# Two inverses in a chunked scan by repeated use of the second power, and evenly paced passes beside them

## The chip, the cores and the metric

The kernel runs as one program on the 8 NeuronCores of one Trainium2 chip. The metric is the device time in microseconds of the slowest core. Each core computes 256 of the 2048 prompt frames itself and, for the recurrent branch, scans all frames that come before its own; the 32 frames of the second request are computed on every core.

## What is computed

One layer of a streaming encoder. The part that matters here is the recurrent branch, a matrix state S per head that is updated token by token:

```python
def step(S, inp):
    r_t, w_t, k_t, v_t, kk_t, a_t = inp
    sa = jnp.einsum("bhvk,bhk->bhv", S, kk_t)
    S = (S * w_t[:, :, None, :]
         - sa[..., None] * (kk_t * a_t)[:, :, None, :]
         + v_t[..., None] * k_t[:, :, None, :])
    return S, jnp.einsum("bhvk,bhk->bhv", S, r_t)
```

There are 8 heads of 64 channels. The kernel computes the recurrence in chunks of 64 tokens, in which the update becomes products of 64x64 matrices and the inverse of a triangular 64x64 matrix per head and chunk.

## The kernel before

**Turns.** `build_rwkv` (line 1585) runs 17 turns: 16 of 128 prompt tokens (two chunks) and a last one of the 32 decode tokens (one chunk). Each engine has a function for a turn: `tensor_turn` (1162), `vector_turn` (1330), `scalar_turn` (1463) and `pool_turn` (1525). Engines wait for each other by counters: `p.done(mm, step, turn)` raises TensorE's, `v.wait(pe, ("L2", g), turn)` makes TensorE wait for VectorE's step L2 of group g. The lists `DVE_BODY`, `ACT_BODY`, `POOL_BODY` and `PE_BODY` (892 to 902) give the order in which each engine raises its steps. The 8 heads are two groups of four, g = 0 and 1; nearly every stage is done for both, one behind the other. `product` (1196) is one step: 8 matmuls of 64x64x64, two heads of a pair of head tiles by two chunks, each with its own quarter of the array. `turned` (1203) is a product with the identity, `chunk` (1210) a product of one chunk.

**The two inverses.** The triangular matrix is split in blocks of 8 tokens. The block diagonal part (AdT, Ad) has the eighth power zero, so its inverse is a product of (1 + N), (1 + N2) and (1 + N4). In the names of `tensor_turn`: N2 and L2 are the second power, turned and not; L4 the fourth power; X1 = 1 + AdT is made on GpSimd; X2 = X1 + L2 X1 and X3 = X2 + L4 X2 are made by a product on TensorE and an addition on VectorE. The part outside the blocks gives y and yt (its turned form), on which the same is done: Y2T and Y2, Y4T, Q1, Q2, Q3. Each product is read out of PSUM by a copy or an addition, some on VectorE (L2, X2, X3, y, Y2T, Q2, Q3), some on ScalarE (N2, L4, Bt, LV, yt, Y2, Y4T). In the trace the buffers share names: `wkv_power` is L2 or L4, Y2T or Y4T, `wkv_power_turned` is N2 or Y2, `wkv_sum` is X1, X2, Q1 or Q2, `wkv_XT` X3, `wkv_YT` y, `wkv_Y` yt, `wkv_QT` Q3, `wkv_RH` RH and `wkv_R` R2.

**After the inverses** each chunk goes through RH, R2, SA and the new state S (and in the turns that give output, O), lines 1296 to 1318.

**The work beside the scan.** A second stream of matmuls, part of the input projection and of the modulation, is laid between the stages (`BesideScan`, line 685). It has 52 blocks of `PASSES` = 24 passes. A pass is one 128x128 matmul over 288 or 400 columns (41 blocks, `wkv_front<-h_...`) or, in the last 11 blocks, which begin in turn 13, a pair of 64-column products with the modulation weights (`wkv_front<-w_raw,silu_c` and `proj_mixed,silu_c`). A turn has four quarters and up to one block in each. Quarter 0 is used in turns 10 to 13 alone, quarters 1 to 3 in turns 1 to 16. `go_on_beside` (1178) is called behind each stage; it counts the product steps done in the turn, finds the quarter by `QUARTERS` (912; `OWN_QUARTERS` in the turns with output), and says through which pass the block is to go:

```python
beside.products(pe, block, at if at <= BURST_AT[quarter] else PASSES - quarters[quarter] + steps_done[0])
```

So in quarters 1 to 3 the first call issues what the rest of the quarter's steps don't need at one pass a step: in turns without output 14, 18 and 10 passes at once, and then one pass for each step. In quarter 0 the first 8 steps have one pass each, the rest follows in a burst.

**What else stands on the queues.** Each engine does the elementwise front of the next turn between its steps (`front(...)`). On VectorE, `mix_beside(1)`, then `kk` and `kk_a` (the part "kkn", 1089) stand ahead of Q2, and `kap` (1094) between Q2 and Q3. `mix_beside` does work in the first two turns only, for the 5 blocks that are mixed with the row before. On ScalarE `take_beside` (824) copies a finished block out of PSUM, stores it, makes the high part of the next weights (`make_hi`, traced at line 735) and loads others; GpSimd then makes their low part (`w_lo`, traced at 740). GpSimd also makes k2, three operations (1030 to 1036). The modulation weights come by DMA into a ring of three tiles (`load_ada`, 795), a block of 24 passes uses three of them.

Of the kernel before, what the change touches and what calls it, by code (L numbers as in the profile page):

```python
# [882 lines left out]
def per_chunk(*steps):  # L883
# [11 lines left out]
            + ["sum", "mean", "oc", "var", "varm", "on", "yg", "yb", "yv", "yr"])  # L895
ACT_BODY = (per_group("Vp", "Kt") + per_group("N2") + per_group("L4") + per_group("Bt", "LV") + per_group("yt") + per_group("Y2") + per_group("Y4T")
            + [(s, c, g) for c in range(CH) for s, g in [("R2", 0), ("R2", 1)] + per_group("SA", "Oa")] + ["osq"])
POOL_BODY = per_group("X1") + per_group("Q1") + ["rstd"]
PE_BODY = (per_group("gb", "gl") + per_group("V", "KtT") + per_group("gk") + per_group("gbr", "gkr") + per_group("N2", "L2") + per_group("L4", "X2")
           + per_group("X3", "BtT", "LV") + per_group("y", "yt") + per_group("Y2T", "Y2") + per_group("Y4T", "Q2") + per_group("Q3")  # L900
           + [(s, c, g) for c in range(CH) for s, g in [("RH", 0), ("RH", 1), ("R2", 0), ("R2", 1)] + per_group("SA", "rS") + per_group("O", "S")]
# [9 lines left out]

QUARTERS = (14, 28, 38, 54)
OWN_QUARTERS = (18, 32, 42, 66)
BURST_AT = (8, 0, 0, 0)

# [15 lines left out]
class Rwkv:  # L931
# [230 lines left out]
    def tensor_turn(self, pe, turn, chunks=CH, beside=None):  # L1162
# [167 lines left out]
    def vector_turn(self, dve, turn, chunks=CH, beside=None):  # L1330
# [132 lines left out]
    def scalar_turn(self, act, turn, chunks=CH, beside=None):  # L1463
# [33 lines left out]
        front("g")
# [978 lines left out]
```

How the kernel before makes its waits and increments, by code:

```python
    def wait(self, eng, step, turn):  # L109
        if turn >= 1 and self.value[turn, step]:
            eng.wait_ge(self.sem, self.value[turn, step])
# [93 lines left out]
    def make_rows(self, pe, s):  # L205
        pe.wait_ge(self.loaded[s], 16)
        for q, rows in enumerate(QUARTER_ROWS):
            mm = pe.matmul(self.ps[0][rows, :], self.k.sil[:, :, s], self.w[:, s % self.NW, q * 512:(q + 1) * 512], start=(s == 0), stop=(s == KD - 1))
        self.rows_s.done(mm, "rows", s + 1)
# [6 lines left out]
    def turn(self, pe):  # L216
        pe.wait_ge(self.kept, 4)
        for j in range(16):
            mm = pe.transpose(self.ps[1][:, 2 * j:2 * j + 2], self.rows[:, j * P:(j + 1) * P], self.k.ident[0:2, 0:2])
        mm.then_inc(self.turned, 1)
# [91 lines left out]
        def load_x(eng, t):  # L312
            _, par, tok, n = tiles[t]
            xn_s.wait(eng, "xn", t - 1)
            if t - 2 >= OWN_TILE0:
                eng.wait_ge(raw_turned, t - 2 - OWN_TILE0 + 1)
            src = k.x_window[t * P:(t + 1) * P, :] if n == P else k.x_sample
            eng.dma_start(xt[0:n, par, :], src).then_inc(x_loaded[par], 16)
# [1 line left out]
        def load_w(eng, n):  # L320
            if n >= 2:
                eng.wait_ge(w_lo_made, n - 1)
            else:
                m.rows_s.wait(eng, "rows", m.NW)
            rt = MIXED[n][0]
            eng.dma_start(w_raw[:, n % 2], w_src[:, :, rt * P:(rt + 1) * P]).then_inc(w_loaded[n % 2], 16)
# [676 lines left out]
    def wait_rows(self, eng, turn):  # L1003
        eng.wait_ge(self.rows_loaded[turn % 2], 16 * ((turn + 1) // 2))
        if turn == LAST:
```

## Time and profile before

| | us |
|---|---|
| timed runs: median (lowest, highest) | 1472.33 (1471.89, 1573.94) |
| the profiled execution | 1470.23 |
| its span on the slowest core, core 1 | 1468.3 |
| the scan in it | from 290.66 to 1059 |
| TensorE busy in the span | 1307.8 (89%) |
| VectorE, ScalarE, GpSimd busy | 728.9, 512.0, 324.0 |

The span is from the first to the last instruction on a core. Busy time of TensorE is the union of its matmuls. Weight loads run beside the matmuls and are a row of their own (PEld). The clock is the mean granted clock of TensorE as a share of 2.4 GHz.

### The profile page before, as it was taken

The page shows a single profiled execution, that of the slowest core. Times are in us where ns is not written, and L with a number is a line of the kernel's source. Part 1 is how long each engine was busy: PE and PEld are TensorE (multiplying, and loading weights), DVE is VectorE, ACT ScalarE, POOL GpSimd, SP SyncE. Part 2 cuts the span into 40 slices and gives each one's busy share as a digit, 9 for nine tenths or more (in the row PEclk, how much of TensorE's full clock was granted, in tenths as well). Part 3 has the DMA queues.
Part 4 walks back from the last instruction along what each step waited for, and adds up shares of the span by engine and source line. Part 5 has one row for each costly group of instructions (what it writes and reads, how often), then busy time and mean ns, then how long its engine had stood idle before and what let it go on. Part 6 is the DMA issues. An engine that isn't in the chain of part 4 may idle for free. (4 is left out here: it accounts for less than half of the span.)

```text
span 1468.3 us, 43894 instructions; the slowest of 8 cores (1451.4 to 1468.3 us)
## 1 busy us (share of the span) xinstructions
PE 1307.8 (89%) x19617; PEld 1182.6 (81%) x19617; DVE 728.9 (50%) x1626; ACT 512.0 (35%) x1130; POOL 324.0 (22%) x295
## 2 busy tenths in 40 slices
PE   3699999899999999999999999986636785999997
PEld 0688999889888889888889888875624685999996
DVE  0564534456454444544444344453537664666564
ACT  1753621133233333332333223322215633544433
POOL 2000001144244434333443223221103101000001
PEclk8699999999999999999999999998767897999998
DMA  8552241122132212122222245322183434555550
GB/s 282 155 155 90 76 118 45 46 71 61 47 76 62 58 43 74 45 69 67 61 59 62 59 119 157 96 82 46 13 237 104 136 105 115 153 163 162 167 160 33
DMA packets 203271, 144.31 MB, mean 98 GB/s; under 512 B 14038, under 2 KB 193604, under 8 KB 202060
## 3 DMA queue, kind: packets, MB, share of 16 engines
q1 hardware_dynamic: 159484, 109.36, 26.2%
q10 hardware_dynamic: 43600, 32.14, 7.8%
q8 instruction: 155, 2.54, 0.7%
q14 instruction: 32, 0.26, 0.1%
HBM read 119.14 MB, written 22.35 MB: 96 GB/s over the span
## 5 line engine op out<-in xcount | busy, mean ns | idle before, releaser
L763 PE MATMUL wkv_front<-h_hi_late,w_hi 128*128 128x400 f32 (+1 forms) x328 | 113.2, 345 | 0.0
L763 PE MATMUL wkv_front<-h_hi_late,w_lo 128*128 128x400 f32 (+1 forms) x328 | 110.9, 338 | 0.0
L763 PE MATMUL wkv_front<-h_lo_late,w_hi 128*128 128x400 f32 (+1 forms) x328 | 110.5, 337 | 0.0
L740 POOL TENSOR_TENSOR w_lo<-w_raw,w_hi 128x1024 fp32r<-128x1024 f32 x33 | 78.9, 2391 | 128.3 <-ACT w_hi L735 119.7
L2297 DVE TENSOR_TENSOR ff_lo<-ff_raw,ff_hi 128x1024 fp32r<-128x1024 f32 x64 | 78.4, 1226 | 41.8 <-ACT ff_hi L2246 41.8
L2007 PE MATMUL ff_ps<-h_hi,ff_hi 128*128 128x288 f32 x256 | 78.3, 306 | 13.6 <-DVE h_lo L2313 13.6
L2246 ACT ACTIVATE ff_hi<-ff_raw 128x1024 fp32r<-128x1024 f32 x64 | 67.6, 1056 | 55.7 <-PE ff_ps L2007 48.9
L2007 PE MATMUL proj_ps<-h_hi_late,h_hi_early 128*128 128x400 f32 (+1 forms) x216 | 78.3, 363 | 0.0
L2007 PE MATMUL proj_ps<-h_lo_late,h_hi_early 128*128 128x400 f32 (+1 forms) x216 | 77.9, 361 | 0.0
L2007 PE MATMUL proj_ps<-h_hi_late,h_lo_early 128*128 128x400 f32 (+1 forms) x216 | 77.7, 360 | 0.0
L2007 PE MATMUL ff_ps<-hidden_hi,ff_hi 128*128 128x288 f32 x256 | 76.5, 299 | 0.6 <-DVE ff_lo L2297 0.6
L2007 PE MATMUL ff_ps<-h_lo,ff_hi 128*128 128x288 f32 x256 | 76.7, 300 | 0.0
L2007 PE MATMUL ff_ps<-h_hi,ff_lo 128*128 128x288 f32 x256 | 76.6, 299 | 0.0
L2007 PE MATMUL ff_ps<-hidden_lo,ff_hi 128*128 128x288 f32 x256 | 75.5, 295 | 0.0
L2007 PE MATMUL ff_ps<-hidden_hi,ff_lo 128*128 128x288 f32 x256 | 75.3, 294 | 0.0
L1530 POOL TENSOR_TENSOR wkv_sum<-wkv_YT,two_identities 128x256 f32<-128x256 f32 x34 | 29.7, 874 | 197.6 <-DVE wkv_YT L1344 197.6
L763 PEld LDWEIGHTS wkv_front<-h_hi_late,w_hi 128*128 128x128 f32 x328 | 61.5, 188 | 5.2
L533 ACT ACTIVATE rows_room<-proj_ps 128x384 f32<-128x384 f32 (+2 forms) x45 | 23.5, 522 | 119.9 <-PE proj_ps L2007 119.8
L763 PEld LDWEIGHTS wkv_front<-h_hi_late,w_lo 128*128 128x128 f32 x328 | 61.6, 188 | 3.9
L763 PEld LDWEIGHTS wkv_front<-h_lo_late,w_hi 128*128 128x128 f32 x328 | 61.7, 188 | 3.5
L1416 DVE TENSOR_TENSOR state<-wkv_x,state 128x128 f32<-128x128 f32 x66 | 18.9, 287 | 86.8 <-PE wkv_x L1214 86.8
L2007 PEld LDWEIGHTS ff_ps<-h_hi,ff_hi 128*128 128x128 f32 x256 | 49.2, 192 | 15.4 <-DVE ff_lo L2297 14.3
(355 smaller groups left out, 3600.5 us busy)
## 6 DMA issues: line engine op xcount, KB each, us to landing
ff_raw<-in_w_ff SPq DMA_DIRECT2D x64, 512.0 KB, 4.1
w_raw<-in_w_in ACTq DMA_DIRECT2D x30, 512.0 KB, 4.9
w_raw<-in_w_ada SPq DMA_DIRECT2D x22, 512.0 KB, 5.6
ada_w<-in_w_ada SPq DMA_DIRECT2D x8, 1024.0 KB, 15.0
x_rows<-in_x_window SPq DMA_DIRECT2D x16, 512.0 KB, 4.8
rows_mixed<-keep_proj SPq DMA_DIRECT2D x14, 576.0 KB, 5.6
w_raw<-in_w_in SPq DMA_DIRECT2D x12, 512.0 KB, 7.0
proj_mixed<-in_w_ada SPq DMA_DIRECT2D x10, 512.0 KB, 4.5
```

The costliest lines, as they stand in the source:

```text
L533: act.activation(unmixed[:, g % 2, 0:width], ps[g % 2][:, 0:width], ACT.Copy).then_inc(taken, 1)
L740: pool.tensor_tensor(self.lo[:, n % 2], self.raw[:, n % 2], self.hi[:, n % 2].bitcast(F32), ALU.subtract).then_inc(self.lo_made, 1)
L763: mm = pe.matmul(self.bank(g)[:, 0:w], weights[:, n % 2, kk, :], h[:, kk, :], start=(kk == 0 and j == 0), stop=last)
L1416: op(dve.tensor_tensor(S, self.slot_chunk(self.x[g], 0, c), S, ALU.add), ("Sa", c, g))
L1530: o.done(pool.tensor_tensor(self.mine(out, g), self.mine(x, g), bcm(k.ii[:, :], 2 * CH), ALU.add), (name, g), turn)
L2007: mm = pe.matmul(out, w(i), x(kt), start=(first and i == 0 and j == 0), stop=(last and i == n - 1 and j == 2))
L2246: hi_s.done(act.activation(whi[:, u % 2], raw[:, u % NRAW], ACT.Copy), u, 1)
L2297: lo_s.done(dve.tensor_tensor(wlo[:, u % 2], raw[:, u % NRAW], whi[:, u % 2].bitcast(F32), ALU.subtract), u, 1)
```

## The change

In both inverses the fourth power is no longer made. The last factor is applied as the second power twice: T = L2 X2, X3 = X2 + L2 T, and U = Y2T Q2, Q3 = Q2 + Y2T U. N2, L4, Y2 and Y4T go, with their copies on ScalarE; T and U come, with a copy each on ScalarE. X3 now waits for T's copy, which waits for X2, and Q3 for U's, which waits for Q2. BtT moves into the stage of L2, LV into that of X2. Two stages more are followed by a call of `go_on_beside`. `QUARTERS` is set to the new counts of steps, `BURST_AT` goes, and the passes of a quarter are spread evenly over its steps. On VectorE the first part of the scan over the decays moves ahead of X3, and Q2 moves ahead of `mix_beside(1)`, `kk` and `kk_a`. On ScalarE the tanh of the next turn (`tz`) and `take_beside(0)` move between the copies of Bt and LV.

```diff
-QUARTERS = (14, 28, 38, 54)
-OWN_QUARTERS = (18, 32, 42, 66)
-BURST_AT = (8, 0, 0, 0)
+QUARTERS = (14, 26, 34, 50)
+OWN_QUARTERS = (18, 30, 38, 62)
...
-            beside.products(pe, block, at if at <= BURST_AT[quarter] else PASSES - quarters[quarter] + steps_done[0])
+            beside.products(pe, block, -(-PASSES * at // (quarters[quarter] - first)))
...
         for g in GROUPS_R:
+            v.wait(pe, ("Lo" if lean(turn) else "Mk", g), turn)
+            product(x, 0, self.Nd, self.Ld, ("L2", g), g)
             v.wait(pe, ("Lk", g), turn)
-            product(y, 1, self.Ld, self.Nd, ("N2", g), g)
-            v.wait(pe, ("Mk", g), turn)
-            product(x, 0, self.Nd, self.Ld, ("L2", g), g)
+            turned(y, 0, bh, 0, ("BtT", g), g)
         go_on_beside()
         for g in GROUPS_R:
-            a.wait(pe, ("N2", g), turn)
             v.wait(pe, ("L2", g), turn)
-            product(x, 1, self.N2, self.L2, ("L4", g), g)
             o.wait(pe, ("X1", g), turn)
-            product(y, 0, self.L2, self.X1, ("X2", g), g)
+            product(x, 1, self.L2, self.X1, ("X2", g), g)
+            a.wait(pe, ("Bt", g), turn)
+            product(y, 1, self.Lk, self.Vp, ("LV", g), g)
         go_on_beside()
         for g in GROUPS_R:
-            a.wait(pe, ("L4", g), turn)
             v.wait(pe, ("X2", g), turn)
-            product(x, 0, self.L4, self.X2, ("X3", g), g)
-            turned(y, 0, bh, 0, ("BtT", g), g)
-            product(y, 1, self.Lk, self.Vp, ("LV", g), g)
+            product(x, 0, self.L2, self.X2, ("T", g), g)
         go_on_beside()
         if ahead:
             self.tensor_front(pe, turn + 1, "kn")
         for g in GROUPS_R:
+            a.wait(pe, ("T", g), turn)
+            product(x, 1, self.L2, self.T, ("X3", g), g)
+        go_on_beside()
...
             a.wait(pe, ("yt", g), turn)
-            product(x, 0, self.y, self.yt, ("Y2T", g), g)
-            product(y, 0, self.yt, self.y, ("Y2", g), g)
+            product(x, 1, self.y, self.yt, ("Y2T", g), g)
         go_on_beside()
         for g in GROUPS_R:
             v.wait(pe, ("Y2T", g), turn)
-            a.wait(pe, ("Y2", g), turn)
-            product(x, 1, self.Y2, self.Y2T, ("Y4T", g), g)
             o.wait(pe, ("Q1", g), turn)
-            product(y, 1, self.Y2T, self.Q1, ("Q2", g), g)
+            product(x, 0, self.Y2T, self.Q1, ("Q2", g), g)
         go_on_beside()
         for g in GROUPS_R:
-            a.wait(pe, ("Y4T", g), turn)
             v.wait(pe, ("Q2", g), turn)
-            product(x, 0, self.Y4T, self.Q2, ("Q3", g), g)
+            product(x, 1, self.Y2T, self.Q2, ("U", g), g)
+        go_on_beside()
+        for g in GROUPS_R:
+            a.wait(pe, ("U", g), turn)
+            product(x, 0, self.Y2T, self.U, ("Q3", g), g)
         go_on_beside()
...
+        for g in GROUPS_R:
+            p.wait(dve, ("Q2", g), turn)
+            o.wait(dve, ("Q1", g), turn)
+            added(self.Q2, self.x, 0, self.Q1, "Q2", g)
         mix_beside(1)
         front("kkn")
-        for g in GROUPS_R:
-            p.wait(dve, ("Q2", g), turn)
-            o.wait(dve, ("Q1", g), turn)
-            added(self.Q2, self.yb, 1, self.Q1, "Q2", g)
         front("kap")
```

TensorE in turn 5, the end of the second inverse before. The rows on `wkv_power_turned` are Y4T, those on `wkv_sum` and the first `wkv_power` Q2, the one of 16 matmuls is Q3 of both groups, the last is RH.

```order
L1199 MATMUL wkv_x<-wkv_power_2824,wkv_power_turned 64x64 x8
L1199 MATMUL wkv_y<-wkv_sum_2826,wkv_power_2824 64x64 x8
L1199 MATMUL wkv_x<-wkv_power_2824,wkv_power_turned 64x64 x8
L1199 MATMUL wkv_y<-wkv_sum_2826,wkv_power_2824 64x64 x8
L763 MATMUL wkv_front<-h_hi_late,w_hi 128x288
L763 MATMUL wkv_front<-h_lo_late,w_hi 128x288
L763 MATMUL wkv_front<-h_hi_late,w_lo 128x288
L763 MATMUL wkv_front<-h_hi_late,w_hi 128x288
L1199 MATMUL wkv_x<-wkv_sum_2827,wkv_power_2825 64x64 x16
L763 MATMUL wkv_front<-h_lo_late,w_hi 128x288
L763 MATMUL wkv_front<-h_hi_late,w_lo 128x288
L1214 MATMUL wkv_x<-state,kap_51 64x64 x8
```

The same engine, turn and place in the changed kernel: U of both groups, six passes, Q3 of both groups.

```order
L1198 MATMUL wkv_x<-wkv_sum_2826,wkv_power_2823 64x64 x16
L763 MATMUL wkv_front<-h_hi_late,w_hi 128x288
L763 MATMUL wkv_front<-h_lo_late,w_hi 128x288
L763 MATMUL wkv_front<-h_hi_late,w_lo 128x288
L763 MATMUL wkv_front<-h_hi_late,w_hi 128x288
L763 MATMUL wkv_front<-h_lo_late,w_hi 128x288
L763 MATMUL wkv_front<-h_hi_late,w_lo 128x288
L1198 MATMUL wkv_x<-wkv_power_by_sum,wkv_power_2823 64x64 x16
```

A stage with two kinds of product became two stages with one kind each, and the passes between them six in place of four or two.

VectorE at the same place before: Y2T's copies, `kk` and `kk_a` of the next turn, Q2, `kap`, Q3.

```order
L1344 COPY wkv_power_2824<-wkv_x 128x256 x2
L1066 TENSOR_TENSOR kk<-kk,wkv_front 128x512
L1066 TENSOR_TENSOR kk_a<-kk,decay_and_a 128x512
L1341 TENSOR_TENSOR wkv_sum_2827<-wkv_y,wkv_sum_2826 128x256 x2
L1066 TENSOR_TENSOR kap_2838<-kk,decays_2851 128x512
L1341 TENSOR_TENSOR wkv_QT<-wkv_x,wkv_sum_2827 128x256 x2
```

VectorE there in the changed kernel.

```order
L1344 COPY wkv_power_2823<-wkv_x 128x256 x2
L1341 TENSOR_TENSOR wkv_sum_2826<-wkv_x,wkv_sum_2825 128x256 x2
L1065 TENSOR_TENSOR kk<-kk,wkv_front 128x512
L1065 TENSOR_TENSOR kk_a<-kk,decay_and_a 128x512
L1065 TENSOR_TENSOR kap_2837<-kk,decays_2850 128x512
L1341 TENSOR_TENSOR wkv_QT<-wkv_x,wkv_sum_2826 128x256 x2
```

Q2 moved ahead of `kk` and `kk_a`, so that all three operations of the next turn's front now stand between Q2 and Q3.

## Rows read from the trace of the kernel before

**Rows 1.** The cores: span and granted clock of the slowest.

```profile
core 1: 1468.3 us, clock 0.938
```

**Rows 2.** Windows, the scan: us; busy PE, PEld, DVE, ACT, POOL; clock; DMA.

```profile
290.00:1056.00 766.00, 726.82 (x15721) 650.17 (x15722) 363.97 (x832) 238.42 (x609) 263.97 (x205) 0.97 0.26 68
```

**Rows 3.** Waits of PE, 290 to 1056 us: total, times, longest.

```profile
PE wkv_front L788 <- DMA proj_mixed<-in_w_ada: 7.4, 2, 7.2
...
PE wkv_x L1214 <- DVE state L1419: 4.0, 8, 0.6
...
PE wkv_x L1199 <- DVE wkv_sum L1341: 1.5, 3, 0.7
```

**Rows 4.** Timeline of PE, turn 5: start, duration, instructions.

```profile
487.63 0.63 PE L1199 MATMUL wkv_y<-wkv_YT,wkv_Y 64*64 64x64 f32 x16
...
488.56 0.63 PE L1199 MATMUL wkv_y<-wkv_YT,wkv_Y 64*64 64x64 f32 x16
489.13 0.40 PE L763 MATMUL wkv_front<-h_hi_late,w_hi 128*128 128x288 f32 x1
489.37 0.29 PE L763 MATMUL wkv_front<-h_lo_late,w_hi 128*128 128x288 f32 x1
...
491.49 0.29 PE L763 MATMUL wkv_front<-h_hi_late,w_lo 128*128 128x288 f32 x1
491.72 0.68 PE L1199 MATMUL wkv_x<-wkv_power,wkv_power_turned 64*64 64x64 f32 x16
492.23 0.63 PE L1199 MATMUL wkv_y<-wkv_sum,wkv_power 64*64 64x64 f32 x16
...
496.00 0.68 PE L1214 MATMUL wkv_x<-state,kap 64*64 64x64 f32 x16
```

**Rows 5.** Timeline of PE, turn 13, passes of the modulation.

```profile
847.50 1.96 PE L788 MATMUL wkv_front<-w_raw,silu_c 128*2 128x64 f32 x64
849.29 0.40 PE L788 MATMUL wkv_front<-proj_mixed,silu_c 128*2 128x64 f32 x8
...
851.06 0.63 PE L1199 MATMUL wkv_y<-wkv_sum,wkv_power 64*64 64x64 f32 x16
...
852.17 1.15 PE L1199 MATMUL wkv_x<-wkv_sum,wkv_power 64*64 64x64 f32 x32
```

**Rows 6.** Timeline of DVE, turn 5, from Y2T's second copy to kap.

```profile
488.78 0.42 DVE L1344 COPY wkv_power<-wkv_x 128x256 f32<-128x256 f32 x1 [0.51 <-PE wkv_x L1199]
489.12 0.68 DVE L1066 TENSOR_TENSOR kk<-kk,wkv_front 128x512 f32<-128x512 f32 x1
489.83 2.29 DVE L1066 TENSOR_TENSOR kk_a<-kk,decay_and_a 128x512 f32<-128x512 f32 x1
...
493.85 0.42 DVE L1341 TENSOR_TENSOR wkv_sum<-wkv_y,wkv_sum 128x256 f32<-128x256 f32 x1 [0.51 <-PE wkv_y L1199]
494.19 0.68 DVE L1066 TENSOR_TENSOR kap<-kk,decays 128x512 f32<-128x512 f32 x1
```

**Rows 7.** Timeline of POOL, turn 5.

```profile
489.17 2.41 POOL L740 TENSOR_TENSOR w_lo<-w_raw,w_hi 128x1024 fp32r<-128x1024 f32 x1 [1.59 <-ACT w_hi L735]
...
494.22 1.79 POOL L1012 TENSOR_TENSOR k<-k,rows_mixed 128x512 f32<-128x512 f32 x1
```

**Rows 8.** Timeline of DVE, turn 1: first instruction of mix_beside(1), and kk behind it.

```profile
316.52 0.14 DVE L146 TENSOR_SCALAR proj_mixed<-proj_out 128x1 f32<-128x1 f32 x1
...
321.40 0.68 DVE L1066 TENSOR_TENSOR kk<-kk,wkv_front 128x512 f32<-128x512 f32 x1
```

**Rows 9.** Timeline of ACT, turn 5, the end of take_beside(2) and R2's copies.

```profile
496.93 1.06 ACT L735 ACTIVATE w_hi<-w_raw 128x1024 fp32r<-128x1024 f32 x1 [0.40 <-ACT proj_out L835]
...
498.63 0.51 ACT L1471 ACTIVATE wkv_R<-wkv_y 128x128 f32<-128x128 f32 x2 [0.64 <-PE wkv_y L1214]
```

**Rows 10.** Timeline of PE, the last turn: Y4T and Q3 of group 0.

```profile
1052.14 0.45 PE L1199 MATMUL wkv_x<-wkv_power,wkv_power_turned 64*64 64x64 f32 x8
...
1053.43 0.45 PE L1199 MATMUL wkv_x<-wkv_sum,wkv_power 64*64 64x64 f32 x8
```

More of the change, by code:

```diff
@@ L895 @@
             + ["sum", "mean", "oc", "var", "varm", "on", "yg", "yb", "yv", "yr"])
-ACT_BODY = (per_group("Vp", "Kt") + per_group("N2") + per_group("L4") + per_group("Bt", "LV") + per_group("yt") + per_group("Y2") + per_group("Y4T")
+ACT_BODY = (per_group("Vp", "Kt") + per_group("Bt") + per_group("LV") + per_group("T") + per_group("yt") + per_group("U")
             + [(s, c, g) for c in range(CH) for s, g in [("R2", 0), ("R2", 1)] + per_group("SA", "Oa")] + ["osq"])
 POOL_BODY = per_group("X1") + per_group("Q1") + ["rstd"]
-PE_BODY = (per_group("gb", "gl") + per_group("V", "KtT") + per_group("gk") + per_group("gbr", "gkr") + per_group("N2", "L2") + per_group("L4", "X2")
-           + per_group("X3", "BtT", "LV") + per_group("y", "yt") + per_group("Y2T", "Y2") + per_group("Y4T", "Q2") + per_group("Q3")
+PE_BODY = (per_group("gb", "gl") + per_group("V", "KtT") + per_group("gk") + per_group("gbr", "gkr") + per_group("L2", "BtT") + per_group("X2", "LV")
+           + per_group("T") + per_group("X3") + per_group("y", "yt") + per_group("Y2T") + per_group("Q2") + per_group("U") + per_group("Q3")
            + [(s, c, g) for c in range(CH) for s, g in [("RH", 0), ("RH", 1), ("R2", 0), ("R2", 1)] + per_group("SA", "rS") + per_group("O", "S")]
@@ L975, in open @@
         ctx.callback(self.stack.close)
-        (self.Nd, self.Ld, self.Lo, self.Lk, self.Mb, self.Mk, self.Vp, self.Kt, self.Bt, self.N2, self.L2, self.L4, self.X1, self.X2,
+        (self.Nd, self.Ld, self.Lo, self.Lk, self.Mb, self.Mk, self.Vp, self.Kt, self.Bt, self.L2, self.T, self.X1, self.X2,
          self.X3, self.y, self.yt, self.Q3, self.LV, self.RH, self.R2, self.SA, self.Oa, self.oc) = (sb(f"wkv_{n}") for n in (
-             "AdT", "Ad", "Ao", "LkT", "MbT", "MkT", "V", "Kt", "Bt", "power2_turned", "power2", "power4", "sum1", "sum2",
+             "AdT", "Ad", "Ao", "LkT", "MbT", "MkT", "V", "Kt", "Bt", "power2", "power2_by_sum", "sum1", "sum2",
              "XT", "YT", "Y", "QT", "LV", "RH", "R2", "SA", "rhoS", "o"))
-        self.Y2, self.Y2T, self.Y4T, self.Q1, self.Q2, self.osq = self.N2, self.L2, self.L4, self.X1, self.X2, self.Oa
+        self.Y2T, self.U, self.Q1, self.Q2, self.osq = self.L2, self.T, self.X1, self.X2, self.Oa
         self.kap[0], self.kh[0], self.bh[0], self.rk = (sb(n) for n in ("kap0", "kh0", "bh0", "r_k"))
@@ L1270, in tensor_turn @@
         for g in GROUPS_R:
+            a.wait(pe, ("T", g), turn)
+            product(x, 1, self.L2, self.T, ("X3", g), g)
+        go_on_beside()
+        for g in GROUPS_R:
             v.wait(pe, ("X3", g), turn)
-            product(x, 1, self.Lo, self.X3, ("y", g), g)
+            product(x, 0, self.Lo, self.X3, ("y", g), g)
             a.wait(pe, ("LV", g), turn)
@@ L1373, in vector_turn @@
             o.wait(dve, ("X1", g), turn)
-            added(self.X2, self.yb, 0, self.X1, "X2", g)
+            added(self.X2, self.x, 1, self.X1, "X2", g)
         mix_beside(0)
         front("sig")
+        front("scan0")
         for g in GROUPS_R:
             p.wait(dve, ("X3", g), turn)
-            added(self.X3, self.x, 0, self.X2, "X3", g)
-        front("scan0")
+            added(self.X3, self.x, 1, self.X2, "X3", g)
         for g in GROUPS_R:
             p.wait(dve, ("y", g), turn)
-            copy(self.y, 1, "y", g)
+            copy(self.y, 0, "y", g)
         front("scan1")
@@ L1386, in vector_turn @@
             p.wait(dve, ("Y2T", g), turn)
-            copy(self.Y2T, 0, "Y2T", g)
-        mix_beside(1)
-        front("kkn")
+            copy(self.Y2T, 1, "Y2T", g)
         for g in GROUPS_R:
@@ L1392, in vector_turn @@
             o.wait(dve, ("Q1", g), turn)
-            added(self.Q2, self.yb, 1, self.Q1, "Q2", g)
+            added(self.Q2, self.x, 0, self.Q1, "Q2", g)
+        mix_beside(1)
+        front("kkn")
         front("kap")
@@ L1485, in scalar_turn @@
         for g in GROUPS_R:
-            p.wait(act, ("L2", g), turn)
-            copy(self.N2, 1, "N2", g)
+            p.wait(act, ("BtT", g), turn)
+            copy(self.Bt, 0, "Bt", g)
+        front("tz")
         take_beside(0)
         for g in GROUPS_R:
-            p.wait(act, ("L4", g), turn)
-            copy(self.L4, 1, "L4", g, self.x)
-        front("tz")
+            p.wait(act, ("LV", g), turn)
+            copy(self.LV, 1, "LV", g)
         for g in GROUPS_R:
-            p.wait(act, ("LV", g), turn)
-            copy(self.Bt, 0, "Bt", g)
-            copy(self.LV, 1, "LV", g)
+            p.wait(act, ("T", g), turn)
+            copy(self.T, 0, "T", g, self.x)
         front("g")
@@ L1501, in scalar_turn @@
         take_beside(1)
-        for g in GROUPS_R:
-            p.wait(act, ("Y2", g), turn)
-            copy(self.Y2, 0, "Y2", g)
         front("W")
         for g in GROUPS_R:
-            p.wait(act, ("Y4T", g), turn)
-            copy(self.Y4T, 1, "Y4T", g, self.x)
+            p.wait(act, ("U", g), turn)
+            copy(self.U, 1, "U", g, self.x)
         take_beside(2)
```

## The prediction

> **What bounds the kernel now.** I read the cores first: the slowest has a span of 1468.3 us [rows 1]; the profiled execution took 1470.23 us, so 1.9 us lie around the span. The median of the three timed runs is 1472.33 us, 2.1 us more. I work the change out as a difference from the profile and put it on the median. Then the windows: from 290 to 1056 us, which is the scan but for its last three microseconds, TensorE is busy 726.82 of 766.00 us at a granted clock of 0.97, VectorE 364, ScalarE 238 and GpSimd 264 us [rows 2]. So inside the scan TensorE sets the time, and a microsecond of its work is a microsecond. The waits of TensorE there are few and small next to that: 7.4 us for DMAs of w_ada (one of 7.2 us), 4.0 us for the state on VectorE in eight pieces, 1.5 us for a sum on VectorE [rows 3]. The timeline of turn 5 shows why: between dependent products stand passes of the block beside the scan, and the copies of ScalarE and VectorE happen under them [rows 4].
>
> **The change part by part.**
>
> *Products.* A step of one group is 8 matmuls (16 records). Inside a stage the steps follow each other at 0.465 us: two of them lie between 487.63 and 488.56 [rows 4]. A turn loses N2, L4, Y2 and Y4T of both groups, 8 steps, and gains T and U of both, 4 steps. That is 4 x 0.465 = 1.86 us less per turn, all of it on TensorE. Turns 1 to 16 give 16 x 1.86 = 29.8 us. (A turn that runs at half clock gives more; I leave that out.)
>
> *More changes between products and passes.* The two inverses have one stage more each, and after each stage passes are called: quarter 1 is entered four times in place of three, quarter 2 the same. The number of passes stays 24 a block, so only the change of shape counts. From the rows: the last step of Y2 starts at 488.56, would end at 489.03, and the first pass starts at 489.13: 0.10. The first pass holds 0.24 (489.13 to 489.37), the steady pitch is (491.49 - 489.37) / 16 = 0.1325: 0.11. The last pass starts at 491.49 and the next product at 491.72: 0.23 against 0.13, so 0.10. The first product step takes 0.51 (491.72 to 492.23) against 0.465: 0.05. Together 0.36 at most per visit; the pieces are rounded up, and I take 0.33 [rows 4]. Where the passes are those of the modulation (short ones), a visit of 16 records lasts from 851.06 + 0.465 = 851.53 to 852.17, 0.64; 64 such records last from 847.50 to 849.29, so 16 are 0.45 and the visit's overhead is 0.19 [rows 5]; I take 0.23 with the first product's 0.05. Turns 1 to 12 pay 2 x 0.33 = 0.66, together 7.9; turn 13 has one of each kind, 0.56; turns 14 to 16 pay 0.46, 1.4. Sum 9.9 us. The Trainium skill, TensorEngine Tiling (Array Packing), section Tiling Modes, says that changing the tiling mode, not just the tile, drains TensorE. The products are 64x64 tiles and the passes use the whole array, so by that rule every extra stage costs, which speaks against the change; the trace agrees, at 0.33 and 0.23 us a visit. With visits at nothing the sum below would be 9.9 us lower.
>
> *The longer chain.* X3 and Q3 now wait for one more trip: product, copy of T or U on ScalarE, product. A trip is 0.22 us from a product's end (488.56) to the start of its copy (488.78), 0.42 of copy [rows 6], and some 0.1 back: 0.75. The other group's step covers 0.465 of it, and the even pacing puts at least four passes (0.24 + 3 x 0.13 = 0.64) behind each of these stages. I cost the trips at nothing in turns 1 to 16; without that cover each would cost up to 0.3.
>
> *What VectorE does before Q3.* This is the place to watch. Before, kk and kk_a of the next turn stood ahead of the sum Q2, under the burst of 18 passes. Now Q2 is ahead and kk, kk_a and kap stand between Q2 and Q3. From the end of the second Q2 product VectorE needs 0.22 + 0.42 (Q2) + 0.68 (kk) + 2.29 (kk_a) + 0.68 (kap) + 0.42 (Q3 of group 0), 4.7 us, with 0.1 more to TensorE [rows 6]. TensorE has in that time 6 passes, U, 6 passes, Q3, 6 passes: 3 x (0.10 + 0.24 + 5 x 0.1325 + 0.10) + 2 x 0.97 = 5.2 us. So it is hidden by 0.3 us. Where w_in rows are still mixed (turns 1 and 2) VectorE has mix_beside(1) as well, 316.52 to 321.40, 4.9 us under GpSimd's work [rows 8]; that is uncovered by 0 to 4.6 us in each of the two turns. I take 1.5 each, less the wait for a sum that goes (part of 1.5 us, [rows 3]): +2.
>
> *Quarter 3.* It begins with 3 passes instead of 10 behind RH, and has 3 instead of 2 behind every later stage. ScalarE's take of quarter 2 and the next weights' high part (0.41 and 1.06) end at 496.93 + 1.06 = 497.99, 2.0 us after RH began at 496.00 [rows 4, 9]. R2's copies, 0.51 for two, can then end 2.5 us after RH began; SA is now due 0.6 + 0.7 + 0.5 + 0.7 = 2.5 us after it. The cost is 0 to 0.3 a turn in twelve turns: +1.2. The third pass behind the later stages covers the waits for the state, 4.0 us in all [rows 3]: 0 to -4, I take -2.
>
> *Last turn.* It has no passes, so both new trips are open: up to 2 x 1.29, the pitch of two such stages in it (1052.14 to 1053.43) [rows 10]. Against that stand 4 half-size steps fewer and shorter stages. Bounds -2 to +2.6; I take 0.
>
> *DMAs of w_ada.* The long wait, 7.2 us [rows 3], is for the third tile of a block. Its place is freed at the end of quarter 1 in both kernels; before, the first burst of quarter 2 (18 passes) asked for it, now the third visit does, two product stages later but with 6 passes ahead in place of 16. Bounds -7 to 0; I take -1.
>
> Sum: -29.8 + 9.9 + 2 + 1.2 - 2 + 0 - 1 = -19.7 us. The profile's 1470.2 becomes 1450.5, the median 1472.3 becomes 1452.6. I say 1452.
>
> **The rivals.**
>
> *A. The whole work comes back.* If the visits cost half (5 us) because waits are inside them, the 7.2 us for w_ada go and the 4.0 us for the state go: -29.8 + 5 - 7 - 4 = -36, 1436 us. For it: the waits exist [rows 3]. Against it: the visit's cost is seen in rows that hold no wait, and the 7.2 us hang on a transfer that the change hardly moves.
>
> *B. VectorE comes late for Q3; slower than before.* kk_a has taken 2.29 us where GpSimd's w_lo (489.17 to 491.58) ran beside it, and ended 0.5 us behind w_lo [rows 6, 7]. If kap too meets a GpSimd operation of 1.79 us [rows 7] it becomes some 2.5; the path is then 0.22 + 0.42 + 0.68 + 3.0 + 2.5 + 0.42 + 0.1 = 7.3 against 5.2, 2.1 us late. In twelve turns that is +25, and 1472.3 - 19.7 + 25 = 1478 us. It decides from a lateness of 1.64 us a turn (12 x 1.64 = 19.7). The Trainium skill, SBUF — State Buffer, section SBUF: two separate sides, says that VectorE operations with two SBUF inputs and GpSimd operations exclude each other on a shared port, the loser waiting for the other's end; kk_a and kap are such operations, and the row of kk_a agrees. Against B: GpSimd's w_lo is started by ScalarE after the take of quarter 1, and by the new order VectorE reaches kk_a about when w_lo ends, later against it than before.
>
> *C. The change of pacing gives nothing back and mixes, takes and trips each cost their upper bound:* -29.8 + 9.9 + 9.2 + 3.6 + 2.6 = -4.5, 1468 us. For it: the slacks of 0.3 and 0 us above are thin. Against it: passes of 400 columns give more cover than those I counted.
>
> **How the numbers follow.** The forecast, 1444 to 1462, has 0.72; A 0.12; B 0.07; C 0.09. Two per cent of 1472.3 is 29.4 us, about what a measurement of this kernel can tell from no change: below 1442.9 counts as faster, above 1501.8 as slower. A gives nearly all of faster, with a little of the forecast's lower end: 0.15. Slower needs far more than B at its price, a lateness of over 4 us a turn ((29.4 + 19.7) / 12): 0.02. The rest is 0.83. The range, 1438 to 1466, leaves out B, part of C and part of A.
>
> **What would show it.** Right: 4 steps fewer a turn at 0.465 us, two visits more at 0.33, the turn from one gb product to the next about 1.2 us shorter in turns 3 to 12, TensorE's idle time in the scan within 5 us of now. Wrong: idle time of TensorE before RH of the first chunk released by wkv_QT on VectorE, turn after turn (B); a pitch of the steps other than 0.465; waits for ScalarE's wkv_R or wkv_power_by_sum.

## The result, and the profile after

The changed kernel takes 1452.46 us (median of 4 runs, 1448.66 to 1454.53) against 1472.11 us of the kernel before: ratio 0.988, interval 0.9862 to 0.9898. The forecast was 1452 us. A second measurement beside later experiments gave 0.986 (0.984 to 0.9881). Some executions of most kernels were disturbed (one of the kernel before here, 1573.94 us); the ratios leave these out and are not quotients of the medians. The experiments below are given as ratios to the kernel before, timed beside them, as its median went from 1463 to 1472 us between batches. One tenth of a per cent is 1.5 us.

The profiled execution took 1454.53 us. Its slowest core, in the view of the cores [rows 1]:

```profile
core 2: 1452.6 us, clock 0.935
```

The scan in the windows (us; busy PE, PEld, DVE, ACT, POOL; clock; DMA), to be held against [rows 2]:

```profile
280.00:1040.00 760.00, 707.41 (x14636) 621.96 (x14635) 365.90 (x836) 215.20 (x540) 262.91 (x205) 0.96 0.26 69
```

TensorE is still busy for 93 % of it. This window begins 6 us ahead of the scan's first product on its core; over the stretch that answers to [rows 2], from 285.75 to 1037.20 us, TensorE is busy 703.4 of 751.5 us, 93.6 % against 94.9 % before. ScalarE lost some 24 us in the scan, VectorE and GpSimd next to nothing. The first part of the page, for the whole program:

```profile
PE 1290.8 (89%) x18561; PEld 1155.7 (80%) x18561; DVE 729.6 (50%) x1626; ACT 488.2 (34%) x1062; POOL 322.4 (22%) x295
```

The page of the kernel before counts 19617 PE records, 1056 more: 4 steps of 16 in each of 16 turns, and 4 of 8 in the last. The change did what it says.

How long a turn takes is read from the gb products (the first stage of a turn) of two turns. Turn 4 is the cleanest, as TensorE waits for nothing in it in either kernel. The timeline of PE, before, the starts of turns 4 and 5:

```profile
423.78 0.68 PE L1199 MATMUL wkv_x<-kap,bh 64*64 64x64 f32 x16
...
466.44 0.68 PE L1199 MATMUL wkv_x<-kap,bh 64*64 64x64 f32 x16
```

The same, after:

```profile
417.82 0.68 PE L1198 MATMUL wkv_x<-kap,bh 64*64 64x64 f32 x16
...
459.23 0.68 PE L1198 MATMUL wkv_x<-kap,bh 64*64 64x64 f32 x16
```

That is 41.41 us, where the kernel before took 42.66: 1.25 less, and 1.20 was forecast (1.86 for four steps, less 2 x 0.33 for two visits). From the start of turn 1 to that of turn 17 the median of the eight cores fell from 733.5 to 718.3 us, by 15.2.

The rows that answer to [rows 4], turn 5, the new stage U and the visit behind it:

```profile
483.44 1.15 PE L1198 MATMUL wkv_x<-wkv_sum,wkv_power 64*64 64x64 f32 x32
484.52 0.40 PE L763 MATMUL wkv_front<-h_hi_late,w_hi 128*128 128x288 f32 x1
484.76 0.29 PE L763 MATMUL wkv_front<-h_lo_late,w_hi 128*128 128x288 f32 x1
...
485.51 1.15 PE L1198 MATMUL wkv_x<-wkv_power_by_sum,wkv_power 64*64 64x64 f32 x32
```

From U to Q3 there are 2.07 us. Two steps are 0.93 and six passes at 0.1325 are 0.80; 0.34 is left for the visit.

The waits of PE from 285 to 1055 us (total, times, longest), against [rows 3]:

```profile
PE wkv_front L788 <- DMA w_raw<-in_w_ada: 8.2, 1, 8.2
PE wkv_x L1213 <- DVE state L1419: 6.6, 15, 0.7
...
PE wkv_x L1198 <- ACT wkv_power_by_sum L1468: 2.9, 2, 1.7
PE wkv_x L1213 <- DVE wkv_QT L1341: 1.9, 2, 1.0
```

The long wait for w_ada is still there. The waits for wkv_power_by_sum are both in the last turn, those for wkv_QT one each in turns 1 and 2. But the wait for the state, which was to shrink, went from 4.0 us in 8 pieces to 6.6 in 15. A timeline of all engines at the end of turn 8 shows it, in the first chunk's state update and the RH of the second chunk behind it:

```profile
616.77 1.04 POOL L1011 TENSOR_TENSOR kk<-rows_mixed,channel_vectors 128x512 f32<-128x512 f32 x1
616.78 0.29 DVE L1416 TENSOR_TENSOR state<-wkv_x,state 128x128 f32<-128x128 f32 x1 [2.76 <-PE wkv_x L1213]
617.11 0.85 DVE L1419 TENSOR_TENSOR state<-state,decays 128x128 f32<-128x128 f32 x1
617.89 0.28 DVE L1416 TENSOR_TENSOR state<-wkv_x,state 128x128 f32<-128x128 f32 x1
617.89 1.04 POOL L1011 TENSOR_TENSOR kk_squares<-kk 128x512 f32<-128x512 f32 x1
...
618.02 0.45 PE L1213 MATMUL wkv_x<-state,kap 64*64 64x64 f32 x8 [0.22 <-DVE state L1419]
618.20 0.88 DVE L1419 TENSOR_TENSOR state<-state,decays 128x128 f32<-128x128 f32 x1
...
619.14 0.45 PE L1213 MATMUL wkv_x<-state,kap 64*64 64x64 f32 x8 [0.67 <-DVE state L1419]
```

Read it by pairs. The sum that takes wkv_x from PSUM is 0.28 or 0.29 us long, beside a GpSimd operation as well. The product state by decays takes 0.29 us where GpSimd is idle, but 0.85 and 0.88 here, and ends 0.15 us behind the GpSimd operation that it met (617.81 and 618.93). It is so in the whole trace: on the eight cores 361 of these products start with no GpSimd operation beside them and none is longer than 0.30 us, while of the 167 that start beside one 164 are; 94 of the sums that take wkv_x start beside one, and the longest of these has 0.29. Both groups' products meet one, and TensorE waits twice. In the kernel before, one of the two met one in such a turn:

```profile
629.27 1.06 POOL L1012 TENSOR_TENSOR kk_squares<-kk 128x512 f32<-128x512 f32 x1
629.67 0.81 DVE L1419 TENSOR_TENSOR state<-state,decays 128x128 f32<-128x128 f32 x1
```

VectorE ahead of Q3 in turn 5 and GpSimd beside it, against [rows 6] and [rows 7]:

```profile
482.11 0.89 DVE L1341 TENSOR_TENSOR wkv_sum<-wkv_x,wkv_sum 128x256 f32<-128x256 f32 x2 [1.18 <-PE wkv_x L1198]
482.91 0.68 DVE L1065 TENSOR_TENSOR kk<-kk,wkv_front 128x512 f32<-128x512 f32 x1
483.63 0.69 DVE L1065 TENSOR_TENSOR kk_a<-kk,decay_and_a 128x512 f32<-128x512 f32 x1
484.24 1.53 DVE L1065 TENSOR_TENSOR kap<-kk,decays 128x512 f32<-128x512 f32 x1
486.24 0.89 DVE L1341 TENSOR_TENSOR wkv_QT<-wkv_x,wkv_sum 128x256 f32<-128x256 f32 x2 [0.47 <-PE wkv_x L1198]
```

```profile
481.36 2.38 POOL L740 TENSOR_TENSOR w_lo<-w_raw,w_hi 128x1024 fp32r<-128x1024 f32 x1 [2.12 <-ACT w_hi L735]
483.70 1.52 POOL L1011 TENSOR_TENSOR k<-decay_and_a,channel_vectors 128x512 f32<-128x512 f32 x1
```

It is the sum of Q3 that waits for TensorE, by 0.47 us. kk_a, 2.29 us before, is 0.69 now, as w_lo ends 0.11 us after it began; kap, 0.68 before, is 1.53, beside the first operation of k2.

### The profile page after: what moved, and what is told of

The parts are those of the page before. It is cut to its first block and busy times, and to the rows that moved or that the text cites. A ratio compares the mean times of both kernels' runs of the same rounds, so it can differ in the third digit from the quotient of the medians.

```text
span 1452.6 us, 41646 instructions; the slowest of 8 cores (1427.3 to 1452.6 us)
## 1 busy us (share of the span) xinstructions
PE 1290.8 (89%) x18561; PEld 1155.7 (80%) x18561; DVE 729.6 (50%) x1626; ACT 488.2 (34%) x1062; POOL 322.4 (22%) x295
## 5 line engine op out<-in xcount | busy, mean ns | idle before, releaser
L763 PE MATMUL wkv_front<-h_hi_late,w_hi 128*128 128x400 f32 (+1 forms) x328 | 123.7, 377 | 0.0
L763 PE MATMUL wkv_front<-h_lo_late,w_hi 128*128 128x400 f32 (+1 forms) x328 | 106.7, 325 | 0.0
L763 PE MATMUL wkv_front<-h_hi_late,w_lo 128*128 128x400 f32 (+1 forms) x328 | 106.6, 325 | 0.0
L1198 PE MATMUL wkv_x<-wkv_sum,wkv_power 64*64 64x64 f32 x2112 | 80.2, 222 | 3.2 <-issue 2.3
L1198 PEld LDWEIGHTS wkv_x<-wkv_sum,wkv_power 64*64 64x64 f32 x2112 | 69.6, 136 | 13.9 <-issue 11.2
L1526 POOL TENSOR_TENSOR wkv_sum<-wkv_YT,two_identities 128x256 f32<-128x256 f32 x34 | 29.8, 878 | 177.0 <-DVE wkv_YT L1344 177.0
```

What stands on the lines that cost most here:

```text
L763: mm = pe.matmul(self.bank(g)[:, 0:w], weights[:, n % 2, kk, :], h[:, kk, :], start=(kk == 0 and j == 0), stop=last)
L1198: mm = pe.matmul(bank[g][h, at:at + C], lhs[h, j, t], rhs[h, j, t], start=True, stop=True)
L1526: o.done(pool.tensor_tensor(self.mine(out, g), self.mine(x, g), bcm(k.ii[:, :], 2 * CH), ALU.add), (name, g), turn)
```

## The experiments

Theory 1: inside the scan the time is TensorE's work, plus 0.33 us for a visit between small products, plus what little TensorE waits; and what it waits more than before comes from the even spread of the passes, which brings VectorE's state update beside GpSimd's kk and kk_squares. Its rivals stand in the expectations.

**Old burst rule with the new products.** In go_on_beside:

```diff
-            beside.products(pe, block, -(-PASSES * at // (quarters[quarter] - first)))
+            beside.products(pe, block, at if at <= BURST_AT[quarter] else PASSES - quarters[quarter] + steps_done[0])
```

> The changed kernel with the burst rule for the passes of the dense projection put back (a burst first in each quarter, then as many passes as steps). Theory 1 (TensorE's own work sets the time; the pacing only has to cover the trips over VectorE and ScalarE): behind the products Q2, U and Q3 stand 2 passes each, 3 x 0.57 + 2 x 0.97 = 3.65 us of cover against the 4.7 us that kk_a, kap and the Q3 sum take on VectorE, so about 1 us late in each of 16 turns: +10 to +17 us on the changed kernel (about 1465), and a wait of wkv_QT in front of RH turn after turn. But the state waits at chunk 1 go back from 6.6 to about 4 us, since the burst of 10 passes behind the first RH is back: -2.5. Rival (the pacing is indifferent, VectorE is never late): 1452 within 3 us.

Measured: 0.9936 (0.9912 to 0.9961), 0.6 to 0.8 % or 8 to 11 us over the changed kernel. Waits of PE, core 1, 285 to 1055 us, and VectorE in turn 5:

```profile
PE wkv_x L1214 <- DVE wkv_QT L1342: 9.2, 9, 1.5
...
PE wkv_x L1214 <- DVE state L1420: 1.7, 6, 0.5
```

```profile
492.59 1.20 DVE L1066 TENSOR_TENSOR kk_a<-kk,decay_and_a 128x512 f32<-128x512 f32 x1
493.71 1.75 DVE L1066 TENSOR_TENSOR kap<-kk,decays 128x512 f32<-128x512 f32 x1
```

The wait for wkv_QT is there in 9 turns, 0.8 to 1.5 us each. It is in turns 1 and 2, which mix rows, and in those where both kk_a and kap are long as here; turns 4, 6 and 9, with a kap of 0.68 us, have none. So the even spread is what keeps Q3 covered, and the price is at the foot of what was expected, because not all turns pay.

**Even spread with the old products.** The same line the other way round, in the kernel before.

> The kernel before with the even spread of the passes alone: same products, same number of visits. Theory 1: the gain of the change is its four products less the two visits, so the pacing alone gives none; it only moves passes away from behind the first RH (3 in place of 10), which brings VectorE's state update beside GpSimd's kk: +2 to +5 us on the kernel before (1474 to 1477), with 6 to 7 us of state waits in place of 4.0. Rival (a part of the 20 us came from the pacing): 1460 to 1468.

Measured: 1.0035 (1.0018 to 1.0052), +5 us. Waits of PE, core 0:

```profile
PE wkv_x L1214 <- DVE state L1419: 6.9, 16, 0.7
```

The state waits come with the spread, without any of the new products. Median turns of the eight cores: turn 3 from 42.07 to 42.59, turn 5 from 40.89 to 41.40, turn 4 (which has no such wait) from 42.66 to 42.61. Turns 1 and 2 are 1.3 and 1.0 longer; their wait for wkv_sum is 1.0 us in place of 0.65. The rival is refuted: the pacing alone gains nothing.

**Two visits more in a turn.** For T and for U:

```diff
             product(x, 0, self.L2, self.X2, ("T", g), g)
+            if g == 0:
+                go_on_beside()
         go_on_beside()
```

> The changed kernel with two visits to the dense projection more in each turn (between the two groups of T and of U), no pass and no product more. Theory 1 (a visit costs 0.33 us in turns 1 to 12 and 0.23 us in the turns with modulation passes): 12 x 2 x 0.33 + 4 x 2 x 0.23 = +9.8 us, 1462. Rival (a visit costs next to nothing, and the 10 us by which the four products fell short of their 30 us went into waits): 1452 within 3 us.

Measured: 0.9919 (0.9892 to 0.9945), 6 to 9 us over the changed kernel. Timeline of PE, core 7, the starts of turns 4 and 5:

```profile
425.06 0.68 PE L1198 MATMUL wkv_x<-kap,bh 64*64 64x64 f32 x16
...
467.16 0.68 PE L1198 MATMUL wkv_x<-kap,bh 64*64 64x64 f32 x16
```

42.10 against 41.41 us: 0.69 for two visits, 0.345 each, with no idle time in either. The visit's price is shown by itself. The whole comes out a little under the 9.8 us expected: turns 1 to 12 together grew by 8.2 us, but turns 13 to 16, which carry the modulation passes, did not, taken together, in this trace. Each of turns 14 to 16 differs by up to 2.6 us between the two traces of the changed kernel, so the price of a visit beside modulation passes is not shown.

**kk of the next turn held until the first chunk's state is done.** In GpSimd's program, pool_turn:

```diff
         if turn > 1:
+            v.wait(pool, ("S", 0, 1), turn - 1)
             front("kk")
```

> The changed kernel, with GpSimd's kk of the turn after next held until VectorE has multiplied the state of the first chunk by its decays. Theory 1 (the state products of the first chunk take 0.85 instead of 0.29 us because kk and kk_squares run beside them): the wait of TensorE for the state falls from 6.6 us to under 1.5 us, -4 to -6 us, 1447. Rival (VectorE's state update is late by its own queue, bh and the sums before it): waits and time as before the edit, 1452 within 2 us; or the later kk makes the norms late, and a wait for kk_squares shows in front of the ss product.

Measured: 0.9805 (0.978 to 0.983), 8 to 11 us under the changed kernel, twice what was expected. The end of turn 8 once more, on core 5:

```profile
617.03 0.29 DVE L1419 TENSOR_TENSOR state<-state,decays 128x128 f32<-128x128 f32 x1
617.24 0.28 DVE L1416 TENSOR_TENSOR state<-wkv_x,state 128x128 f32<-128x128 f32 x1
617.56 0.29 DVE L1419 TENSOR_TENSOR state<-state,decays 128x128 f32<-128x128 f32 x1
...
617.66 0.70 PE L1213 MATMUL wkv_x<-state,kap 64*64 64x64 f32 x16
617.93 1.04 POOL L1011 TENSOR_TENSOR kk<-rows_mixed,channel_vectors 128x512 f32<-128x512 f32 x1 [1.19 <-DVE state L1419]
```

All four state products of turns 1 to 12 are 0.29 us now, TensorE's idle time in turns 3 to 12 is nil on the median core, no wait of RH for the state is left in them, and nothing else came late. The Trainium skill, SBUF — State Buffer, section SBUF: two separate sides, has VectorE operations with both inputs in SBUF and GpSimd operations shut each other out; this pair of traces agrees, with 0.85 and 0.88 us beside kk and kk_squares, 0.29 without them, and 0.28 for the sum with an input in PSUM. Why twice as much as expected: I had counted the idle time alone. A turn with two waits, 0.89 us of idle, got 1.16 shorter (turn 3 from 41.36 to 40.20, median of the cores), and one with a single wait of 0.39 got 0.62 shorter (turn 7 from 40.82 to 40.20). So a wait that pulls RH's two groups apart costs 0.2 to 0.3 us more than the idle time, alone or with a second one. The rows show most of it: RH ran as two rows of 8, 0.45 us each, in place of one of 16, 0.70. The waits are in eight of turns 3 to 12, which together fell by 8.3 us.

**No visit behind T.** The go_on_beside() behind T goes; the products for the norms of the next turn's kk follow at once.

> The changed kernel without the visit behind T: only the norms' products stand between T and X3, and the passes of that visit move into the next. Theory 1 (a visit costs 0.33 us and nothing needs this one): -0.34 in each of turns 1 to 12 and -0.2 to -0.3 in turns 13 to 16, -5 us, 1447 to 1448. Rival (the passes there are the cover of ScalarE's copy of T): a wait for wkv_power_by_sum in front of X3 in every turn, of 0.3 to 0.8 us, and a time at or above 1452.

Measured: 0.9862 (0.984 to 0.9884), not told apart from the changed kernel by the time. Timeline of PE, core 5, turns 4 and 5:

```profile
419.40 0.68 PE L1198 MATMUL wkv_x<-kap,bh 64*64 64x64 f32 x16
...
460.61 0.68 PE L1198 MATMUL wkv_x<-kap,bh 64*64 64x64 f32 x16
```

The norms' products in this turn:

```profile
432.64 1.09 PE L1139 MATMUL wkv_front<-identity,mask_lt 128*64 128x128 f32 x16
```

41.21 us: 0.20 less, not 0.34. No wait for wkv_power_by_sum appeared outside the last turn, so the cover was not needed; but the visit was cheaper than others. Behind it stand the norms' products, whose rows have a tiling of 128*64, neither that of the passes (128*128) nor that of the products (64*64): without the visit there is still a change from T to them and one to X3. That this is the reason is argued from the rows, not tried.

**The burst rule in the last quarter alone.**

> The changed kernel with the burst rule put back in the last quarter of a turn alone: 10 passes behind the first RH in place of 3. Theory 1 (the even spread brings VectorE's state update earlier, beside GpSimd's kk): the waits for the state go back from 6.6 to about 4 us and each turn from 3 to 12 that waits gets 0.4 to 0.7 us shorter, -3 to -6 us, 1446 to 1449. Rival (the waits belong to the shorter chain of products ahead of them, not to the spread): state waits and time as now, 1452 within 2 us.

Measured: 0.9871 (0.9846 to 0.9896), by the time alone not told apart from the changed kernel. Waits of PE, core 6:

```profile
PE wkv_x L1213 <- DVE state L1419: 3.2, 7, 0.5
```

The waits halve, to about what they were before the change, and turns 3, 5 and 8 fall by 0.5 us on the median core, while turns 4 and 9 stay within 0.06. Turns 1 to 12 fall by 3.3 us together; turn 13 is 2.0 longer in this trace, which takes much of it back. With the state waits as they were before, turns 3, 4, 5 and 8 are 1.19 to 1.22 us shorter than in the kernel before: the products less the visits, as forecast. So it is the first visit of the last quarter, 3 passes in place of 10, that moved the state update under kk and kk_squares; the products are innocent of it.

**One inverse at a time.** First the first alone in the new form, then the second, both with the even spread (each with its own quarter ends: 14, 26, 36, 52 and 14, 28, 36, 52).

> Only the first inverse uses the second power twice (even spread as in the changed kernel); the second keeps its fourth power. Theory 1 (the gain is a sum of products and visits, equal for both inverses): 2 products fewer and 1 visit more a turn on the kernel before with the even spread (1476): 16 x 0.93 - 12 x 0.33 - 4 x 0.23 = 10 us less, 1464 to 1467, and 0.60 us less in turn 4. Rival (one inverse held the chain and carries the whole gain): 1476 or 1452.

> Only the second inverse uses the second power twice (even spread as in the changed kernel); the first keeps its fourth power. Theory 1: as for the first inverse alone, 1464 to 1467, and 0.60 us less in turn 4 than with the old products. Rival: 1476 or 1452, the complement of the first inverse alone.

Measured: 0.9947 (0.9918 to 0.9975) and 0.9942 (0.992 to 0.9964). Against the old products with the even spread, 1.0035, each half gains 0.9 %, 13 us by the ratios, a little over the 10 us expected; the intervals hold 10. The first inverse alone, core 5, turns 4 and 5:

```profile
424.56 0.68 PE L1198 MATMUL wkv_x<-kap,bh 64*64 64x64 f32 x16
...
466.57 0.68 PE L1198 MATMUL wkv_x<-kap,bh 64*64 64x64 f32 x16
```

42.01 us; the second alone has 42.03, the old products with the even spread 42.61. Half the gain each, 0.60 and 0.58, as expected; neither inverse carries it alone. One thing they do not share: turn 1 takes 46.94 with the first alone and 45.93 with the second alone. In the second's new form the mixing of turns 1 and 2 stands behind the sum Q2 instead of ahead of it; that this is the reason was not tried.

**The changed kernel again, and towards a better one.** The first of these is the changed kernel itself. The second joins the later kk and the dropped visit behind T. The third also drops the visit behind X2 and LV, and takes the first quarter's 24 passes in one visit behind gk (behind gkr in turns with output) in place of four. The fourth also takes the second quarter's in one visit behind X3:

```diff
-        def go_on_beside():
+        def go_on_beside(whole=False):
...
-            beside.products(pe, block, -(-PASSES * at // (quarters[quarter] - first)))
+            beside.products(pe, block, PASSES if whole else -(-PASSES * at // (quarters[quarter] - first)))
...
             product(y, 0, kh, kap, ("gk", g), g)
-        go_on_beside()
+        if lean(turn):
+            go_on_beside(whole=True)
...
             product(y, 1, self.Lk, self.Vp, ("LV", g), g)
-        go_on_beside()
```

> The changed kernel itself once more, beside the two below: 0.988 of the kernel before. Theory 1 and its rivals expect the same of it; it is the measure for the two below.

> The changed kernel with both edits that gained: kk held until the first chunk's state is done, and no visit behind T. Theory 1 (both take time from TensorE's own path, so they add up): -1.2 a turn in the turns that waited for the state, -0.19 a turn for the visit, 8 to 12 us under the changed kernel, ratio 0.979 to 0.982. Rival (they overlap, the one hides the other): no faster than the later kk alone, 0.9805.

> As the kernel with both edits, and besides no visit behind X2 and LV, and in the first quarter, whose passes stand in turns 10 to 16 alone, one visit with all 24 passes in place of four. Theory 1 (a visit that lies between two stages of small products costs 0.33 us; one beside other whole-array products less; the trips there are covered, as turns 3 to 9 show, which have no passes in the first quarter and no idle there): 16 x 0.33 behind X2, and in turns 10 to 16 some 0.6 to 0.8 us each, 5 + 5 us, ratio 0.972 to 0.976. Rival (the passes were the cover): waits for wkv_sum in front of T and for wkv_power in front of X2, and a time no better than with the two edits.

> As the kernel with six visits less, and all 24 passes of the second quarter behind X3: no visit stands between the products of Y and the first of Y2T. Theory 1: -0.34 in each of turns 1 to 12 and -0.23 later, less 0.1 for the second group's copy of Y, which then comes just late: -3 to -5 us, ratio 0.972 to 0.974. Rival (here the passes were needed: ScalarE's and VectorE's copies of Y and its transpose, and GpSimd's Q1, come late): a wait for wkv_Y or wkv_sum of 0.3 to 1 us in every turn, and 0.9755 or more.

| kernel | ratio to the kernel before | interval |
|---|---|---|
| changed kernel, again | 0.986 | 0.984 to 0.9881 |
| later kk, no visit behind T | 0.9791 | 0.9778 to 0.9805 |
| six visits less | 0.9755 | 0.974 to 0.977 |
| seven visits less | 0.9764 | 0.9747 to 0.978 |

The two edits are at least not at odds; that they add up shows in the turns (turn 4 falls by 0.20, turn 3 by 1.2), but the ratio is not told apart from the later kk alone. Six visits less is faster again. Its turns 4 and 5, core 1:

```profile
417.16 0.68 PE L1198 MATMUL wkv_x<-kap,bh 64*64 64x64 f32 x16
...
458.04 0.68 PE L1198 MATMUL wkv_x<-kap,bh 64*64 64x64 f32 x16
```

40.88 us: another 0.34, one visit at its price. The sums between X2 and T lie under the other group's step and LV. Thin cover shows in turns 10 and 11 alone, with a wait of 0.19 and 0.28 us for wkv_power_by_sum in front of X3. The first quarter's passes stand in turns 10 to 13 alone, not up to turn 16; turns 10 to 12 fell by 0.66 to 1.04 against the second kernel, so the visits dropped there gave 0.3 to 0.7 a turn, less than the 0.6 to 0.8 expected. The seventh visit, behind Y, brought nothing; on core 5 in turn 4:

```profile
436.96 1.42 PE L1198 MATMUL wkv_x<-wkv_Y,wkv_YT 64*64 64x64 f32 x32
437.18 0.38 ACT L1463 ACTIVATE wkv_Y<-wkv_y 128x256 f32<-128x256 f32 x1 [0.55 <-PE wkv_y L1198]
```

The second group's products need the copy that ends at 437.56. TensorE's idle time grows by 0.11 a turn and the stage takes 1.42 instead of 1.15 us, so 0.27 of the 0.34 goes back at once; turn 4 is 40.86, a gain of 0.02. Here the forecast of a gain was wrong: I had counted the gap and again not what the wait costs besides. The version with six visits less is the best found, 2.3 to 2.6 % under the kernel before.

## Why the prediction was right, and where it was not

The time came out at the forecast, and its main steps hold: products and visits, each confirmed by itself, make the gain. The terms for the mixes, the last quarter and the DMAs were wrong, and that the forecast came within a microsecond is luck.

- *Products.* Four steps of 0.465 us a turn: confirmed by turn 4 (1.25 against 1.20 together with the visits) and by the halves (0.60 and 0.58).
- *Visits.* 0.33 us: 0.345 by the two added visits. The part of turns 1 to 12, 7.9 of the 9.9 us, stands; the 0.23 us beside modulation passes was not measured by itself. The rule cited with it (the Trainium skill, TensorEngine Tiling (Array Packing), section Tiling Modes: a change of tiling mode drains TensorE) agrees; a visit beside the norms' products is only worth 0.20.
- *Longer chain.* No wait for wkv_power_by_sum in ordinary turns. Hidden, as said, and with room to spare behind T.
- *VectorE before Q3.* Hidden in turns 3 to 12 as said, by 0.47 us in turn 5 (0.3 was forecast, where the prediction's own figures, 5.2 less 4.8, give 0.4). The operations differ: kk_a shrank and kap grew, as each now meets another part of GpSimd's work. Rival B's mechanism is real but needs thinner cover: with 2 passes a visit it cost 0.8 to 1.5 us in 9 turns. In the changed kernel its row, a wait for wkv_QT turn after turn, is absent.
- *Mix in turns 1 and 2: +2.* A wait of 0.97 us for wkv_QT is there in each, but turn 1 fell by 0.68 and turn 2 by 0.85, where 1.2 was to be had without it: +0.9 in all. The step was right, the term twice too large.
- *Quarter 3: +1.2 and -2.* Both failed. No wait for wkv_R appeared on the profiled core, and a single one (0.36 us, turn 3) on the others. And "the third pass behind the later stages covers the waits for the state" failed in sign: I looked at the passes ahead of the wait and not at when the state update would meet GpSimd. With 3 passes instead of 10 behind the first RH the update comes earlier, under kk and kk_squares. Shown by the even spread with old products (6.9 us of waits), the burst in the last quarter (3.2) and the later kk (none). Its size: turns 3, 5, 6, 8, 11 and 12 fell by 0.67 to 0.72 us instead of 1.20, turns 7 and 10 by about 1.0 (medians of the cores): some +3.4 us in all. So of turns 3 to 12, which were all to be 1.2 us shorter, only 4 and 9 were.
- *DMAs of w_ada: -1.* The wait did not go (8.2 us, in turn 16). Nor is it the same on every core: over the eight the waits for w_ada came to 0.4 to 7.4 us before, median 1.4, and to 0.2 to 8.2 after, median 1.8. The 7.2 us of [rows 3] were those of the slowest core. *Last turn: 0.* From its first gb product to its last output product it took 35.1 us before and 36.2 after, median of cores that spread over 31 to 40.
- *Waits.* The prediction calls TensorE's waits few and small, but leaves out the largest of that window: 10.7 us for wkv_o in the two turns with output; and 5.0 for the state on GpSimd in turn 1. Both are as long after the change, so the sum does not suffer.

Put together with the terms as the runs have them: -29.8 + 9.9 + 0.9 + 3.4 = -15.6 us. Turns 1 to 13 bear them out: there the terms give -24.2 + 8.5 + 0.9 + 3.4 = -11.4, and on the median core these turns fell by 11.8 and 12.0 us in the two traces of the changed kernel. The median of the eight cores' spans fell by 18.8 and 18.9. So 7 us lie outside turns 1 to 13, where the terms give 4. Turns 14 to 16 differ by 5 us between the two traces of the changed kernel, and what moved in them, and ahead of and behind the turns, was not tried. The interval of the ratio, -15 to -20 us, holds the sum as well as the spans. The terms fall 4 us short of the 19.7 forecast, and that the median met 1452 within a microsecond is chance as far as the runs show.

TensorE's idle time in turns 1 to 16 rose from 31.9 to 35.9 us on the median core, within the 5 us that the prediction had named.

Rival A needed the waits for w_ada and the state to go and visits at half price: the state waits grew, the visits cost full price, and the w_ada waits stayed as they were. Rival C needed the upper bounds together: takes and trips cost next to nothing in turns 1 to 16.

## What to carry to other kernels

Where one engine is busy nine tenths of the time, count its instructions and its changes of shape, in turns where it waits for nothing: the two prices, 0.465 us a step and 0.34 us a visit, told what the halves, the two added visits and the visit behind X2 did to turn 4 to within some hundredths of a microsecond. They overstated two edits: a visit beside products of a third shape gave 0.20, and one whose passes had covered a copy gave 0.02. A change of pacing moves every engine's work against the others' as well: look up what each VectorE operation with both inputs in SBUF will stand beside on GpSimd after the move, not only whether it is covered. And a visit that covers nothing is a price without a return: the timeline shows which ones (turns without passes ran without a wait there).

## What the runs showed that I had not expected

- A VectorE product of 0.29 us in front of TensorE's critical product cost 1.16 us a turn because of two GpSimd operations that nobody was waiting for yet; one wait in GpSimd's program took back 0.6 to 0.8 % of the kernel.
- A stage whose two groups are pulled apart by waits costs 0.16 to 0.27 us more than TensorE's idle time (0.89 idle, 1.16 in the turn; 0.39 idle, 0.62 in the turn; 0.11 idle, 0.27 in the stage).
- A change between passes and products costs 0.345 us between small products, 0.20 beside the norms' products.
